# Twelve and eight shared down products moved from the routing stage to the opening of the experts' stage

### What does this kernel compute?

```python
def moe_ffn(h, router_w, router_bias, w_gate, w_up, w_down, sh_gate, sh_up, sh_down):
    scores = jax.nn.sigmoid(jnp.matmul(h, router_w, preferred_element_type=F32))
    ...  # group-limited choice of TOP_K = 8 of 64 experts: idx
    w = jnp.take_along_axis(scores, idx, axis=-1)
    w = w / jnp.sum(w, axis=-1, keepdims=True) * ROUTED_SCALE
    shared = (jax.nn.silu(h @ sh_gate) * (h @ sh_up)) @ sh_down
    return routed_experts(h, idx, w, w_gate, w_up, w_down) + shared

    f = moe_ffn(tokens, ...)                    # in hybrid_layer
    x = x + mx[5] * f[:b * n].reshape(b, n, d)  # and cx likewise, with_ctx
```

### What does the change do?

The routing stage no longer computes the shared down products and their additions, and no longer lists the extra blocks or loads experts' weights. Its last work is the ordered list, copied to SBUF, and the second span's hidden values. The experts' stage loads all four first sets itself. It opens with the search for the first blocks' slots, and the shared products and additions stand between and behind these. The extra blocks are found ahead of block 2's values on VectorE (EXTRAS_AT = 2), spread by a matmul in block 3, and listed ahead of block 4's values; the engines that read their count wait for it. The body of `find_extras`, left out below, is the same instructions as before, reading the copied list `r["sorted"]` in place of PSUM. The shared hidden values and down weights now lie in tiles that both stages see, and the products use the PSUM tile and the result tile of the blocks.

```diff
-                sp.wait_ge(listed_early, 1)
-                for j in range(2):
-                    load_gate_up(sp, A, layer, r, first_uses(layer)[j], r["w_gu"][j], ahead)
-                    load_down(sp, A, layer, r, first_uses(layer)[j], r["w_down"][j], ahead)
-
+                sp.wait_ge(down_in, 16)
                 sp.wait_ge(zeroed, 2 * 16 * (tiles + 1))
-                sp.wait_ge(ahead, 16 * 6)
...
                 pe.wait_ge(hid_done, 1)
                 if NSPAN > 1:
                     hidden(1)
-                pe.wait_ge(down_in, 16)
-                pe.wait_ge(gates, NSPAN)
-                for n, (i, h) in enumerate(jobs):
-                    if i == (NTX if NSPAN > 1 else NTX // 2) and h == 0:
-
-                        pe.wait_ge(hid_done, NSPAN)
-
-                        pe.wait_ge(placed, 1)
...
-                    if n == len(jobs) - 2:
-
-                        pe.wait_ge(extras, 1)
-                        nc.tensor.matmul(ps_c[:, 4 * E:4 * E + 2 * MAX_EXTRA], ones[:, :], dg[:, :, :].rearrange("p a b -> p (a b)"), start=True, stop=True).then_inc(listed, 1)
-                    if n >= 2:
-
-                        pe.wait_ge(scaled, n - 1)
-                    for a in range(2):
-                        last = nc.tensor.matmul(ps_y[:, h, :], hid[:, a, i * P:(i + 1) * P], wd[:, a, h * BANK:(h + 1) * BANK], start=(a == 0), stop=(a == 1))
-                    last.then_inc(y_done, 1)
+
+                pe.wait_ge(placed, 1)
+                nc.tensor.matmul(ps_c[:, 2 * E:3 * E], indices[:, :], perm[0:E, :], start=True, stop=True)
+                nc.tensor.matmul(ps_c[:, 3 * E:4 * E], tallies[:, :], perm[0:E, :], start=True, stop=True).then_inc(ordered, 1)
...
                 o(v.tensor_scalar(rank[:, :, :], rank[:, :, :], -1.0, None, ALU.add))
+
+                dve.wait_ge(ordered, 1)
+                o(v.tensor_copy(r["expert"][:, 0:E], ps_c[0:1, 2 * E:3 * E]))
+                o(v.tensor_copy(r["sorted"][:, :], ps_c[:, 2 * E:4 * E]))
                 if NSPAN > 1:
                     hidden_values(1)
-
-                dve.wait_ge(gates, NSPAN)
-                for n in range(len(jobs) // 2):
...
-                dve.wait_ge(ordered, 1)
-                first, expert = r["first"], r["expert"]
-                nc.vector.tensor_copy(expert[:, 0:E], ps_c[0:1, 2 * E:3 * E]).then_inc(listed_early, 1)
-                for n in set(HALVES[layer]):
...
-                dve.sem_inc(extras, 1)
-                o(v.tensor_scalar(r["n_i"][:, 0:1], cumx[0:1, E - 1:E], 1.0, None, ALU.add))
-                o(v.memset(first[:, 0:1], 0.0))
-                for n in range(len(jobs) // 2, len(jobs)):
-                    add_results(n)
-
-                dve.wait_ge(listed, 1)
-                o(v.tensor_copy(expert[:, E + 1:E + 1 + MAX_EXTRA], ps_c[0:1, 4 * E:4 * E + MAX_EXTRA]))
-                o(v.tensor_copy(first[:, 1:1 + MAX_EXTRA], ps_c[:, 4 * E + MAX_EXTRA:4 * E + 2 * MAX_EXTRA]))
...
             def arrived(n):
 
-                return n // NW + (1 if n % NW >= 2 else 0)
+                return n // NW + 1
 
             @block.sync
             def _(sp):
-                for n in range(2, N_EXP - 1):
+                for n in range(N_EXP - 1):
...
+                def add_shared(n):
+                    i, h = jobs[n]
+                    x, s = g["x"][:, i, h * BANK:(h + 1) * BANK], 0 if i < NTX else 1
+
+                    dve.wait_ge(sh_done, n + 1)
+                    if n >= 2:
+                        dve.wait_ge(sh_added, n - 1)
+                    v.tensor_tensor(tmp[:, n % 2, :], ps_y[:, h * BANK:(h + 1) * BANK], gate[:, s, h * BANK:(h + 1) * BANK], ALU.mult).then_inc(sh_scaled, 1)
+                    dve.wait_ge(sh_scaled, n + 1)
+                    v.tensor_tensor(x, x, tmp[:, n % 2, :], ALU.add).then_inc(sh_added, 1)
+
+                o = Own(dve, own)
+                expert, first = r["expert"], r["first"]
+
+                def find_extras():
...
+                    dve.sem_inc(extras, 1)
+                    o(v.tensor_scalar(r["n_i"][:, 0:1], cumx[0:1, E - 1:E], 1.0, None, ALU.add))
+                    o(v.memset(first[:, 0:1], 0.0))
+
+                def list_extras():
+
+                    dve.wait_ge(listed, 1)
+                    o(v.tensor_copy(expert[:, E + 1:E + 1 + MAX_EXTRA], ps_up[0:1, 0:MAX_EXTRA]))
+                    o.then(v.tensor_copy(first[:, 1:1 + MAX_EXTRA], ps_up[:, MAX_EXTRA:2 * MAX_EXTRA]))
+                    dve.sem_inc(counted, 1)
+
+                find(0)
+                find(1)
+                place_in(0)
+                find(2)
+                place_in(1)
+                for n in range(2):
+                    add_shared(n)
+                place_in(2)
                 find(SEEK)
+                for n in range(2, len(jobs)):
+                    add_shared(n)
+                o(v.memset(ones[:, :], 1.0))
                 for b in range(NB):
+                    if b == EXTRAS_AT:
+                        find_extras()
+                    if b == EXTRAS_AT + 2:
+                        list_extras()
 
...
                     act.wait_ge(out_ready, b + 1)
+                    if b == 0:
+
+                        act.wait_ge(sh_added, len(jobs))
                     if b >= 2:
 
                         act.wait_ge(scattered, 16 * (b - 1))
                     nc.scalar.activation(res[:, b % 2, :], ps_y[:, :], ACT.Copy, scale=wt[:, b, :]).then_inc(res_done, 1)
 
-                for n in range(2, NW):
+                for n in range(NW):
                     load_down(act, A, layer, r, ORDER[n], w_down[n % NW], dn_in[n % NW])
                 turn(0)
...
-                for b in range(SEEK):
-                    slots_of(b)
+                def shared_down(n):
+                    i, h = jobs[n]
+                    if n >= 2:
+
+                        pe.wait_ge(sh_scaled, n - 1)
+                    for a in range(2):
+                        last = nc.tensor.matmul(ps_y[:, h * BANK:(h + 1) * BANK], r["sh_hid"][:, a, i * P:(i + 1) * P],
+                                                r["sh_down"][:, a, h * BANK:(h + 1) * BANK], start=(a == 0), stop=(a == 1))
+                    last.then_inc(sh_done, 1)
+
+                slots_of(0)
+                slots_of(1)
+                shared_down(0)
+                shared_down(1)
+                slots_of(2)
+                for n in range(2, 8):
+                    shared_down(n)
                 turn(0)
+                for n in range(8, len(jobs)):
+                    shared_down(n)
                 for b in range(NB):
                     gate_up(b)
                     if b + 1 < NB:
                         turn(b + 1)
                     if b + SEEK < NF:
                         slots_of(b + SEEK)
+                    if b == 0:
+
+                        pe.wait_ge(sh_scaled, len(jobs))
+                    if b == EXTRAS_AT + 1:
+
+                        pe.wait_ge(extras, 1)
+                        nc.tensor.matmul(ps_up[:, 0:2 * MAX_EXTRA], ones[:, :], dg[:, :, :].rearrange("p a b -> p (a b)"), start=True, stop=True).then_inc(listed, 1)
                     if b:
                         down(b - 1)
                     turn_hidden(b)
```

More of the change, by code:

```diff
@@ L1619, in route_and_share @@
     NSPAN = len(SPANS)
-    jobs = [(i, h) for i in range(tiles) for h in range(2)]
     with ExitStack() as es:
@@ L1637, in route_and_share @@
         ones = sb("ones", [P, P])
-        extra = sb("extra", [P, E])
         tally = sb("tally", [P, 1])
@@ L1644, in route_and_share @@
         indices = sb("indices", [E, P])
-        cap = sb("cap", [P, E])
         one_of = sb("one_of", [P, E])
[L1647 to L1651, removed]
         wgu = sb("wgu", [P, 2, KT, HID])
-        wd = sb("wd", [P, 2, D])
+        wd, hid = r["sh_down"], r["sh_hid"]
         sig = sb("sig", [P, 2, TOK])
-        hid = sb("hid", [P, 2, TOK])
-        tmp = sb("tmp", [P, 2, BANK])
         zero = sb("zero", [P, D])
@@ L1662, in route_and_share @@
         ps_y = es.enter_context(nc.psum_tensor(f"rt_ps_y_{layer}", [P, 2, BANK], F32))
[L1663 to L1666, removed]
+        names = "router_in gu_in down_in zero_set zeroed logits scored own chosen ranked spread gates gu_done sig_done half_hid hid_done placed ordered"
+        with stage(nc, f"route{layer}", names) as (block, router_in, gu_in, down_in, zero_set, zeroed, logits, scored, own, chosen, ranked, spread, gates,
+                                           gu_done, sig_done, half_hid, hid_done, placed, ordered):
             @block.sync
@@ L1744, in _ @@
                     hidden(1)
-                pe.wait_ge(down_in, 16)
-                pe.wait_ge(gates, NSPAN)
-                for n, (i, h) in enumerate(jobs):
-                    if i == (NTX if NSPAN > 1 else NTX // 2) and h == 0:
-                        pe.wait_ge(hid_done, NSPAN)
-                        pe.wait_ge(placed, 1)
```

(74 more changed lines are left out.)

### Where does the old version spend its time?

How to read it: one execution, slowest core, us unless ns; L and a number is a source line. 1 busy time by engine, 2 the same in 40 slices (tenths; PEclk the granted TensorE clock), 3 DMA queues, 4 the chain that set the end, 5 groups by cost and what they waited for, 6 DMA issues and landing times. The chain is left out here.

```text
span 3107.4 us, 32368 instructions
## 1 busy us (share of the span) xinstructions
PE 2597.5 (84%) x11060; PEld 1439.4 (46%) x11061; DVE 1188.8 (38%) x2591; ACT 716.8 (23%) x1111; POOL 544.7 (18%) x348
## 2 busy tenths in 40 slices
PE   5999857678979999999997599867686988888884
PEld 2578434435534444444444258534443433433442
DVE  3557659632432222222221557657434211111112
ACT  2123542311012222222221214532110211111220
POOL 0014006200012222222221004115000111212120
PEclk7999988788989999999998699978688999999997
DMA  6110015323159899999995411015234799999995
GB/s 204 43 54 28 1 37 182 112 75 121 55 204 322 243 309 381 369 358 360 339 353 129 123 55 54 1 59 163 61 139 178 264 383 379 379 361 377 372 365 155
DMA packets 194087, 632.84 MB, mean 204 GB/s; under 512 B 40821, under 2 KB 104821, under 8 KB 143113
## 3 DMA queue, kind: packets, MB, share of 16 engines
q1 hardware_dynamic: 143530, 401.63, 34.3%
q0 software_dynamic: 32832, 101.22, 13.8%
q10 hardware_dynamic: 17568, 127.93, 10.3%
HBM read 569.89 MB, written 79.17 MB: 209 GB/s over the span
## 5 line engine op out<-in xcount | busy, mean ns | idle before, releaser
L2176 DVE TENSOR_TENSOR ex_sig<-ex_sig,ex_ps_g 128x256 f32<-128x256 f32 x111 | 46.8, 421 | 1043.7 <-ACT ex_sig L2213 1043.7
L2281 PE MATMUL ex_ps_g<-moe_w_gu,ex_rowsT 128*128 128x512 f32 x704 | 313.5, 599 | 2.6 <-ACT ex_rowsT L2193 2.2
L2055 POOL DMA_INDIRECT expert_sums<-ex_res,ex_at_out x111 | 176.0, 1585 | 712.0 <-DMA expert_sums<-ex_res,ex_at_out 380.2
L538 PE MATMUL p_ps<-w_in_t,rowsT 128*128 128x256 f32 x1056 | 230.8, 380 | 3.7 <-PE p_ps L538 3.0
L2205 ACT ACTIVATE ex_res<-ex_ps_y,ex_wt 128x1024 f32<-128x1024 f32 x111 | 123.7, 1114 | 447.4 <-issue 255.4
L2044 POOL DMA_INDIRECT ex_rows<-h_rows,ex_at_in x113 | 138.6, 1226 | 449.1 <-DVE ex_at_in L2133 415.5
L538 PEld LDWEIGHTS p_ps<-w_in_t,rowsT 128*128 128x128 f32 x1056 | 199.6, 190 | 35.2 <-issue 8.6
L2281 PEld LDWEIGHTS ex_ps_g<-moe_w_gu,ex_rowsT 128*128 128x128 f32 x704 | 132.1, 193 | 153.4 <-issue 149.8
L540 PE MATMUL p_ps<-rowsT,w_in_t 128*128 128x512 f32 (+1 forms) x544 | 189.7, 509 | 5.7 <-PEq L166 3.7
L2276 PE MATMUL ex_ps_g<-moe_w_gu,ex_rowsT 128*64 128x512 f32 x496 | 164.2, 634 | 33.7 <-DMA ex_w_gu<-in_exp_w_up 21.0
L2213 ACT ACTIVATE ex_sig<-ex_ps_g 128x256 f32<-128x256 f32 x111 | 42.7, 385 | 603.9 <-PE ex_ps_g L2281 369.0
(11 more groups left out here) (386 smaller groups left out, 3903.4 us busy)
## 6 DMA issues: line engine op xcount, KB each, us to landing
moe_w_gu<-in_exp_w_gate SPq DMA_DIRECT2D x64, 1024.0 KB, 11.4
moe_w_gu<-in_exp_w_up SPq DMA_DIRECT2D x64, 1024.0 KB, 18.4
moe_w_down<-in_exp_w_down ACTq DMA_DIRECT2D x60, 1024.0 KB, 11.0
rec_w_mod<-in_w_mod SPq DMA_DIRECT2D x80, 512.0 KB, 4.7
ex_w_gu<-in_exp_w_gate SPq DMA_DIRECT2D x32, 1024.0 KB, 10.2
ex_w_down<-in_exp_w_down ACTq DMA_DIRECT2D x32, 1024.0 KB, 11.5
ex_w_gu<-in_exp_w_up SPq DMA_DIRECT2D x32, 1024.0 KB, 16.9
rowsT<-in_exp_w_gate SPq DMA_DIRECT2D x32, 1024.0 KB, 14.9
```

The costliest lines, as they stand in the source:

```text
L538: last = nc.tensor.matmul(ps[:, n % 8, 0:width], hT[:, k, t0:t0 + P], w[:, c % 2, k, :], start=(k == 0), stop=(k == KT - 1))
L2055: pool.indirect_dma_start(out=y_dram[:, :], out_offset=bass.IndirectOffsetOnAxis(ap=at_out[:, b, :], axis=0), in_=res[:, b % 2, :], in_off ...
L2281: last = nc.tensor.matmul(ps_g[:, 0:2 * HID], rowsT[:, k * P:(k + 1) * P], w[:, :, k, :], start=(k == 0), stop=(k == KT - 1))
```

### What were the times without the change?

| | before |
|---|---|
| time, median of 3 runs | 3118.54 us (3110.03 to 3118.87) |
| profiled execution, its own time | 3109.16 us |
| its span in the profile | 3107.4 us |
| TensorE (PE) busy | 2597.5 us, 84% |
| VectorE (DVE) busy | 1188.8 us, 38% |
| ScalarE (ACT) busy | 716.8 us, 23% |
| GpSimd (POOL) busy | 544.7 us, 18% |
| HBM read, written | 569.89 MB, 79.17 MB |

### Did it help?

The edit saved 1.5% of the run time.

The median fell from 3115.07 us (3110.03 to 3118.87, 4 runs) to 3066.02 us (3061.07 to 3073.25, 4 runs). The ratio is 0.9845, with a 95% interval of 0.9819 to 0.9872, or 48 us less (40 to 56).

A forecast was written before the change was run, and what follows sets the result against it. The prediction took a serial chain from routing to each layer's first experts' matmuls, not the DMA queues, as the limit there. Gains of 22 + 18 + 2 - 2 = 40 us gave 3079 us, range 3064 to 3094.

The forecast's parts named there:

- The chain: Passage from routing to experts: first gate and up start 22 us sooner in layer 0, 18 in layer 1.
- The forecast's times of day: Layer 0: stage ends near 836.3 us, first one-hot about 838.6, gate and up about 868; layer 1: 2361.5, 2364, 2386.
- The products fill the search: Layer 0: seek with first two products about 12.5 us, ten more 14, turning of rows with its clearance 2.5.
- The listing: VectorE, third block: the listing's 7.5 us fits 8.3 of idle time; 2 us charged for it and contention.
- A TensorE kept busy: First gate and up group, 8.6 and 9.3 us for sixteen matmuls: may give back 1 to 2 us in each layer.
- The fear of the loads: Each layer: four experts' weights loading at once delay first gathers about 30 us, giving about 3130 us; chance of slower 0.03.
- The sum: Whole kernel: 22 + 18 for the layers' openings, 2 for busy TensorE, less 2 for listing and contention, 40 us.

### Why was the prediction right, and what it mis-sized?

The kernel became 48 us faster (ratio 0.9845, 0.9819 to 0.9872). The main cause is that two pieces of work left the serial chain between routing and the first expert's matmuls: the shared down products now run while TensorE would wait for one-hots, slots and gathered rows, and the listing of extra blocks runs in VectorE's idle time of a later block. With both put back on the chain and everything else of the change kept, the kernel took 3113.7 us beside 3114.8 before the change. With the products alone put back some 30 of the 48 us were lost, with the listing alone some 17.

1. *The chain.* The prediction read a serial chain at the opening of each experts' stage. From the end of the hidden values (layer 0) or of the ranking (layer 1) to the first gate and up matmuls it was 56.6 and 46.8 us, and became 34.0 and 29.0. It forecast gains of 22 and 18 there; 22.6 and 17.8 were measured. In layer 1 the closeness is in part luck: the first one-hot came 4.8 us after the ranking and not 6.3, and from it to the first group it took 24.2 us and not 22. The forecast's times of day (a start at about 868 us in layer 0) were not met, as the first group starts at 878.07: that execution reached the untouched loading of the router's weights 7.7 us later (763.4 instead of 755.7) and ran the second half of the hidden values in 16.82 us instead of 14.08. The latter is not the change's work: with two of the four weight sets loaded later, and the same code up to that point, it took 14.08 us again. A forecast of this kind has to be a length from a fixed event, not a time of day.

2. *The products fill the search.* The prediction let the twelve products of layer 0 run while the first blocks' rows are searched and gathered, 29 us from the first one-hot to the first group. Right: 29.9 were measured, and with the products back in the routing stage the two stretches grew by 12.2 and 11.5 us. The filling is not free: with the products left out they shrink by 10.2 and 5.8 us, so of about 36 us of TensorE work 16 stay exposed.

3. *The listing.* The prediction let its 7.5 us fit an idle gap of 8.3 us and charged 2 us for it and for contention. It fitted, with 0.68 us to spare (1.72 in layer 1, where it is 6.5 us long), and in layer 0 the blocks around it keep their spacing. Nothing of the 2 us charged shows. Put ahead of the first one-hot again, the listing lengthens the two stretches by 9.2 and 7.1 us.

4. *A TensorE kept busy.* Right in kind and forecast as a gain of 1 to 2 us in each layer, entered as 2 in all. The granted clock in layer 0, by stretches that end where the first gate and up begins and go on from there (PE, PEld, DVE, ACT, POOL busy, then the clock as a share of full speed, DMA share, GB/s), is before the change:

```profile
871.00:890.00 19.00, 4.46 (x26) 3.44 (x26) 6.85 (x26) 0.81 (x1) 4.71 (x4) 0.55 0.94 380
890.00:932.00 42.00, 41.41 (x160) 20.03 (x161) 8.47 (x33) 7.94 (x13) 8.44 (x6) 0.96 0.33 73
```

and after it:

```profile
848.00:878.00 30.00, 25.39 (x74) 12.15 (x75) 21.70 (x48) 1.02 (x1) 4.63 (x4) 0.86 0.97 394
878.00:919.00 41.00, 40.64 (x172) 20.04 (x170) 17.18 (x74) 7.81 (x13) 7.45 (x5) 1.00 0.43 116
```

Before, TensorE was busy 4.46 of 19 us ahead of the group, at a mean clock of 0.55, close to the lower of its two levels (1.2 and 2.4 GHz), and it carried this into the first matmuls: 8.61 us for 16 against 7.03. After, it was busy 25.39 of 30 us and the following stretch runs wholly at 2.4 GHz. Counted up to the fifth expert's load, the effect is 1.2 us in layer 0 and 2.1 in layer 1, 3.3 together. Behind a wait left unfilled the same group took 8.61, 10.00 and 10.20 us (before the change, with the products left out, and with them in the routing stage). The Trainium skill's TensorE: Matmul & The Clock Gate, in "What's actually happening", says that the throttled clock is the default and activity releases it; the traces agree, with 7.03 us behind the filled wait and these three behind the unfilled ones. It also says that the slow phase at the start of a kernel varies from run to run; no run here shows that.

5. *The fear of the loads.* The strongest way to a slower kernel was that four experts' weights in flight would delay the first gathers by some 30 us in each layer, to about 3130 us. (Twice 30 us on top of the forecast of 3079 would be 3139; the sum was wrong by 9.) It did not happen: with the same loads and the products left out, so that nothing hides the gathers, the first rows were turned 11.7 us after their gather was issued, against 10.7 before the change. And with two of the four sets loaded later the kernel took 3063.7 us and kept both stretches within 0.3 us. Nor are the early loads a gain: in layer 1 before the change the share in which the DMA engines were busy was 0.29 in the 30 us ahead of the fifth expert's load and 1.01 in the 165 us behind it, so the stretch bound by loads starts with that load, which is tied to the first blocks' matmuls. It moved by 36.2 us in layer 1 (from 2435.39 to 2399.17), 34.1 of them the start of the first group.

6. *The sum.* It was 22 + 18 + 2 - 2 = 40. The terms measured are 22.6 + 17.8 + 3.3 - 0 = 43.7, inside the 40 to 56 us of the interval. What was too small is the effect of the busy TensorE, 3.3 us for 2, together with a charge of 2 that did not fall due. The forecast of 3079 us was still 13 us too high, and the measured 3066 lies only 2 us inside its range of 3064 to 3094. Of the 13 us, 3.5 lie in its starting point (a median of 3118.5, which became 3115.1 with a fourth execution), 4 in the terms, and the other 5 in no term. So the mechanism is borne out more closely than the time.

What stays open: the two profiled executions differ by 42.2 us, made up of 43.7 us of these terms, 10.4 that the second was behind when the first stretch began, 2.9 gained from the fifth load of layer 0 to the ranking of layer 1, and 6 gained in the rest of layer 1. The 2.9 are not the change's work: that part took 1425.4 us before and 1422.4 in the changed kernel, but 1418.9 with both parts put back. The rest of layer 1, from the fifth expert's load to the last load of the combine stage, took 647.7 us before, 641.6 in the changed kernel, 643.2 with two sets loaded later, and 646.7 to 650.3 in the other four kernels. The two kernels that keep both parts of the change are the shortest, but there is one trace of each, and nothing in the runs tells a cause from chance; these 6 us are not counted as the change's work.

### What carries over to other kernels?

When a stage ends with work that nobody needs soon and the next begins with a chain of small, dependent steps, let the stage end at the result that the chain needs and put the late work between its steps; read from the idle gaps of each engine how much fits. The late work then also keeps TensorE's clock up for what follows, which shows in the length of the first matmul group. Check with one run that undoes all of it that the parts account for the whole gain, and add up lengths from a fixed event rather than times in two traces.

### What did the runs show of the hardware?

- Leaving work out of a wait made later work slower: with the 36 us of products removed, TensorE's mean clock in the 20 us ahead of the first group was 0.50 of full speed, the first 16 gate and up matmuls of layer 0 took 10.00 us, not 7.03, and the two layers together gave back 4.9 of the 16.0 us gained ahead of these groups.
- Four experts' weights (12 MB) issued at once, in place of the last two (6 MB), left the gathers' latency nearly alone: from the issue of the first gather to the turning of its rows it was 10.7 us before the change (876.52 to 887.18) and 11.7 in the run without products (853.06 to 864.76), with the DMA engines busy for 0.94 and 0.96 of the time.
- The same VectorE instruction (a compare of 128 by 64) took 0.19 us before the change in layer 0 and 0.20 in layer 1, 0.45 and 0.20 in the third block, and 1.30 and 1.33 where the listing opens the experts' stage. What held it was not tried.
